# The scatter of expert rows: one plain fp32 product in place of two fp32r passes

### What does this kernel compute?

```python
# D_MODEL 2048, SEQ 256, 16 experts of width 512 in 4 groups
def _hier_moe(h, ...):
    g_probs = softmax(hf @ w_group_router + b_group_router)
    p_g, g_idx = lax.top_k(g_probs, 1)
    ...
    top_v, top_i = lax.top_k(e_sel, 2)                 # two experts of one group for each token
    w_pair = p_g * jax.nn.softmax(top_v, axis=-1)
    combine = sum(one_hot(expert_ids, 16) * w_pair[..., None], axis=1)
    a = jnp.einsum('nd,edf->nef', hf, w_gate)
    v = jnp.einsum('nd,edf->nef', hf, w_up)
    act = jax.nn.silu(a) * v * combine[:, :, None]
    return jnp.einsum('nef,efd->nd', act, w_down)

def reference(x, ...):
    h = _rmsnorm(x, g_mix); u = h @ w_in
    ... pooled windows and a 2-D Fourier transform of u give mixed ...
    x = x + mixed @ w_out
    h2 = _rmsnorm(x, g_ffn)
    x = x + _hier_moe(h2, ...)
    return _rmsnorm(x, g_final)
```

### What does the change do?

`scatter` makes one product with `expert` and `put_t` in plain fp32. ScalarE copies each block from PSUM once; VectorE's subtraction, its semaphore and the wait for the two-deep buffers are gone, and `expert` holds all four blocks of a pair. The same is done in the loop for further rounds, which the inputs here don't enter.

```diff
-        put_t = sb("put_t", [COLS, TURN_PAIRS, SEQ], f32r)
+        put_t = sb("put_t", [COLS, TURN_PAIRS, SEQ])
...
-        expert_hi = sb("expert_hi", [COLS, 2, BLK], f32r)
-        expert_lo = sb("expert_lo", [COLS, 2, BLK], f32r)
+        expert = sb("expert", [COLS, NB, BLK])
...
             def scatter(i, n, t, dst):
 
-                rows = put_t[:, i, t * P:(t + 1) * P]
-                nc.tensor.matmul(dst[:, :], rows, expert_hi[:, n % 2], start=True, stop=False)
-                return nc.tensor.matmul(dst[:, :], rows, expert_lo[:, n % 2], start=False, stop=True)
+                return nc.tensor.matmul(dst[:, :], put_t[:, i, t * P:(t + 1) * P], expert[:, n], start=True, stop=True)
 
             def first_sums(pair, n):
 
-                pe.wait_ge(down_lo, pair * NB + n + 1)
+                pe.wait_ge(rows_out, pair * NB + n + 1)
...
-                            pe.wait_ge(down_lo, pair * NB + n + 1)
+                            pe.wait_ge(rows_out, pair * NB + n + 1)
...
                     used(pair, 4 * NB + (n // 2 + 1) * FC - 1)
-                    if n >= 2:
-                        act.wait_ge(swap_full, order[("sum", pair, n - 2, TC - 1)] + 1)
-                    nc.scalar.copy(expert_hi[:, n % 2], bank[2 + n][:, :]).then_inc(down_hi, 1)
+                    nc.scalar.copy(expert[:, n], bank[2 + n][:, :]).then_inc(rows_out, 1)
...
-            def low_of(n):
-
-                return nc.vector.tensor_tensor(expert_lo[:, n % 2], bank[2 + n][:, :], expert_hi[:, n % 2].bitcast(f32),
-                                               ALU.subtract)
-
...
-            def rest_out(pair, n):
-
-                dve.wait_ge(down_hi, pair * NB + n + 1)
-                low_of(n).then_inc(down_lo, 1)
-
...
             def first_half(pair):
 
-                rest_out(pair, 0)
-                rest_out(pair, 1)
                 for n in range(2):
...
             def second_half(pair):
 
-                rest_out(pair, 2)
-                rest_out(pair, 3)
                 for t in range(TC):
```

More of the change, by code:

```diff
@@ L222, in build @@
         act_ready = sem("act_ready")
-        down_hi = sem("down_hi")
-        down_lo = sem("down_lo")
+        rows_out = sem("rows_out")
         last_full = sem("last_full")
@@ L232, in build @@
         more_act = sem("more_act")
-        more_hi = sem("more_hi")
-        more_lo = sem("more_lo")
+        more_rows = sem("more_rows")
         more_squares = sem("more_squares")
@@ L786, in more_turn @@
                     for n in range(NB):
-                        pe.wait_ge(more_lo, (turn * TURN_PAIRS + i) * NB + n + 1)
+                        pe.wait_ge(more_rows, (turn * TURN_PAIRS + i) * NB + n + 1)
                         for t in range(TC):
@@ L977, in more_turn @@
                         act.wait_ge(slot_free[s], turn * LAPS + spent[s] + j // MORE_SLOTS + 1)
-                        if n >= 2:
-                            act.wait_ge(more_full, turn * len(more_uses) + more_order[("sum", i, n - 2, TC - 1)] + 1)
-                        nc.scalar.copy(expert_hi[:, n % 2], bank[2 + n][:, :]).then_inc(more_hi, 1)
+                        nc.scalar.copy(expert[:, n], bank[2 + n][:, :]).then_inc(more_rows, 1)
             with act.If(more > 1):
@@ L1395, in more_turn @@
                     for n in range(NB):
-                        dve.wait_ge(more_hi, pair * NB + n + 1)
-                        low_of(n).then_inc(more_lo, 1)
                         for t in range(TC):
```

### What did one profiled run look like?

How to read it: one execution, slowest core, us unless ns; L and a number is a source line. 1 busy time by engine, 2 the same in 40 slices (tenths; PEclk the granted TensorE clock), 3 DMA queues, 4 the chain that set the end, 5 groups by cost and what they waited for, 6 DMA issues and landing times.

```text
span 725.3 us, 7291 instructions
## 1 busy us (share of the span) xinstructions
PE 653.8 (90%) x3060; PEld 352.5 (49%) x3060; DVE 226.0 (31%) x367; ACT 142.7 (20%) x214; POOL 18.7 (3%) x16
## 2 busy tenths in 40 slices
PE   5999999999998998999899999898887989898692
PEld 4887889887775542333343333343222434332231
DVE  2644537355556411302311401511210231040024
ACT  3563435344442002001000100100100100010024
POOL 0000000010103000000000000000000000000002
PEclk9999999999999999999999999999999999999995
DMA  9999751156858399999999999999999999999983
GB/s 314 300 351 302 287 175 58 63 206 230 325 191 319 109 381 423 384 388 396 422 416 381 422 421 378 423 422 413 395 422 418 410 420 422 408 419 422 413 324 118
DMA packets 61076, 244.63 MB, mean 337 GB/s; under 512 B 7280, under 2 KB 9584, under 8 KB 44528
## 3 DMA queue, kind: packets, MB, share of 16 engines
q1 hardware_dynamic: 60368, 243.86, 85.8%
q10 hardware_dynamic: 672, 0.26, 0.2%
HBM read 242.01 MB, written 2.10 MB: 337 GB/s over the span
## 4 chain that ended last, share of the span: by engine, by line
PE 69%; DMA 12%; SPq 8%; DVE 5%; ACT 3%; issue 1%; ACTq 0%; DVEq 0%
PE bank L620 19%; PE bank L648 14%; DMA slot<-in_w_up 11%; SPq L378 8%; PE bank L433 8%; PE bank L435 8%; PE bank L434 8%; PE bank L664 3%; PE bank L587 2%; PE bank L665 2%; PE bank L589 1%; PE bank L504 1%; PE bank L513 1%; DVE xs L1271 1%; DMA gmix<-in_g_mix 1%
## 5 line engine op out<-in xcount | busy, mean ns | idle before, releaser
L620 PE MATMUL bank<-slot,picked 128*64 128x512 f32 x1024 | 227.0, 595 | 18.3 <-DMA slot<-in_w_up 10.3
L620 PEld LDWEIGHTS bank<-slot,picked 128*64 128x64 f32 x1024 | 74.1, 137 | 160.4 <-issue 159.7
L648 PE MATMUL bank<-slot,act_cols 128*64 128x512 f32 x512 | 118.8, 612 | 4.3 <-ACT act_cols L924 3.4
L1066 DVE TENSOR_TENSOR w_lo<-slot,w_hi 128x1024 fp32r<-128x1024 f32 x64 | 80.9, 1266 | 94.1 <-ACT w_hi L828 93.8
L433 PE MATMUL bank<-w_hi,tr_hi 128*128 128x512 f32 x256 | 101.9, 398 | 1.2 <-DVE w_lo L1066 1.2
L435 PE MATMUL bank<-w_hi,tr_lo 128*128 128x512 f32 x256 | 100.3, 392 | 0.0
L434 PE MATMUL bank<-w_lo,tr_hi 128*128 128x512 f32 x256 | 100.0, 391 | 0.0
L828 ACT CAST w_hi<-slot 128x1024 fp32r<-128x1024 f32 x64 | 67.0, 1048 | 94.6 <-PE bank L435 94.6
L648 PEld LDWEIGHTS bank<-slot,act_cols 128*64 128x64 f32 x512 | 35.2, 139 | 73.4 <-issue 64.4
L1260 DVE SCALAR_TENSOR_TENSOR act_rows<-bank,slot_scale,silu 128x512 f32<-128x512 f32 x8 | 6.0, 750 | 191.2 <-ACT silu L920 191.2
L433 PEld LDWEIGHTS bank<-w_hi,tr_hi 128*128 128x128 f32 x256 | 48.2, 188 | 16.4 <-DVE w_lo L1066 3.5
(11 more groups left out here) (131 smaller groups left out, 344.3 us busy)
## 6 DMA issues: line engine op xcount, KB each, us to landing
slot<-in_w_gate SPq DMA_DIRECT2D x64, 1024.0 KB, 21.6
slot<-in_w_up SPq DMA_DIRECT2D x64, 1024.0 KB, 20.9
slot<-in_w_down SPq DMA_DIRECT2D x64, 1024.0 KB, 19.7
slot<-in_w_out SPq DMA_DIRECT2D x16, 1024.0 KB, 5.1
slot<-in_w_in SPq DMA_DIRECT2D x15, 1024.0 KB, 11.9
xs<-in_x SPq DMA_DIRECT2D x4, 512.0 KB, 9.4
out_y<-slot SPq DMA_DIRECT2D x4, 512.0 KB, 3.7
slot<-in_w_in SPq DMA_DIRECT2D x2, 512.0 KB, 7.6
```

Of the source, the lines that this page charges most:

```text
L620: last = nc.tensor.matmul(bank[which][e * CAP:(e + 1) * CAP, :], picked[:, kk, at:at + CAP], slot[slabs[e]][:, k * BLK:(k + 1) * BLK], sta ...
L648: last = nc.tensor.matmul(bank[2 + 2 * half + n][e * CAP:(e + 1) * CAP, :], act_cols[:, c, e * CAP:(e + 1) * CAP], slot[s][:, at:at + BLK] ...
L1066: nc.vector.tensor_tensor(w_lo[:, h], slot[j % MIX_SLOTS][:, h * HALF:(h + 1) * HALF], w_hi[:, h].bitcast(f32), ALU.subtract).then_inc(lo_ ...
```

### What were the times without the change?

| | |
|---|---|
| time, median of 3 runs | 728.36 us (725.26 to 730.07) |
| profiled execution: its time, its span | 727.15 us, 725.3 us |
| TensorE busy (matmul) | 653.8 us, 90% |
| VectorE busy, ScalarE busy | 226.0 us (31%), 142.7 us (20%) |
| DMA, mean over the span | 337 GB/s, 244.63 MB |
| scatter, L664 and L665 | 64 passes each |
| subtraction L1265, copy L956 | 20.7 us and 17.3 us busy, 32 of each |
| chain that ended last | PE 69%, DMA 12%, SPq 8%, DVE 5%, ACT 3% |

### What was expected?

TensorE was taken to pace the expert stage from 242 to about 476 us, weight loads after that. Gains of 2.4 us early and 0.7 us in the tail, about 3.1 us, gave 725.2 us, range 721.5 to 728.8.

### What happened to the run time?

The edit hardly moved the run time (+0.39%).

The change made the kernel slower by about 2.8 us: 730.22 us (727.91 to 731.98) against 727.45 us, medians of 20 runs each, ratio 1.0039 with a 95% interval of 1.0029 to 1.0049. The prediction had forecast 725.2 us. Ratios with an interval are formed from all runs of both kernels and need not equal the quotient of the medians.

A forecast was written before the change was run, and what follows sets the result against it.

The forecast's parts named there:

- the price of the product: Scatter on TensorE: one plain fp32 product of 512 columns takes 0.44 to 0.45 us, replacing two passes of 0.23 us each.
- The other side: Scatter products take 0.86 us instead of 0.44, adding 27 us of TensorE: about 742 us; slower by over 1%: 0.05.
- The tail term: At the kernel's end: the last subtraction, 0.70 us on the chain, goes wholly.
- the early term: First four pairs, paced by TensorE: slots 4 to 5 us earlier, of which the loads take in 2.4 us.

### Why was the prediction wrong?

The forecast was a gain of about 3.1 us, 725.2 us with a range of 721.5 to 728.8; the kernel lost 2.8 us and took 730.22 us. The main cause: one plain fp32 product with 128 weight columns and 512 columns to stream takes TensorE 0.96 us, and the high and low fp32r passes together took 0.46 us back to back. Between the down products two plain products took 1.91 us where two pairs of passes, the first pass longer, took 1.12 us. That is 0.4 us a product, 25 us of TensorE for 64 products; its busy time rose by 24.3 us. All but about 5 us of it is hidden, and the gain from the removed subtraction does not pay for that rest. Measured apart: with two fp32r passes and no subtraction the kernel took 0.26% less than before, with the plain product and the subtraction kept 0.85% more, with both changes 0.39% more (2.8 us).

**The step that failed: the price of the product.** The prediction held TensorE's own work to be unchanged. It took 0.23 us for a plain fp32 product of 256 columns, from 15 rows in 3.40 us, and so 0.44 to 0.45 us for 512 columns, equal to the two passes. It counted records of the trace as products. The whole group that it read from:

```profile
L504 PE MATMUL bank<-mid,slot x32: 379/379/383, 115.8 to 122.5; 128*128 128x256 f32 x32
```

There are 32 records, and the loops there (4 groups, 2 halves, 2 chunks) make 16 products. Each plain fp32 product has two records, so one of 256 columns took 0.45 us, and by this one of 512 takes an estimated 0.9 us. The changed kernel shows the same: 128 records for 64 products. The fp32r lines show one record each, 64 and 64 for 64 high and 64 low passes. The Trainium skill, "FP8 and Floating Point Precision", section "TensorE Precision Notes", says that true fp32 takes 4 passes through the array. This trace agrees: 0.96 us is about four times the 0.23 us of one fp32r pass.

**The other side had the right mechanism and the wrong size.** The prediction named a dearer product as the strongest way to a loss, with 0.86 us a product, 27 us in all and 742 us as the time, and gave a loss of over 1% a chance of 0.05. The price was close; 742 us was far too much. Three things took it back. First, the adds hide behind the longer products: at the end of a pair, copy, subtraction, four scatters and the waits for the adds took 4.2 us before (297.75 to 301.96 us), and copy and scatters take 4.5 us after (299.29 to 303.82 us): 0.3 us more, though four products alone cost 2 us more and only 0.7 us of subtraction went. The four products between the down products have nothing to hide behind, and cost 0.8 us for each two. So a pair costs 1.5 to 1.9 us, not 8 x 0.4 to 0.5, 3.2 to 4 us. Second, where the loads set the pace, TensorE's slack took up the lag: waits for gate and up weights fell from 18.3 to 7.8 us, and a lag of 5.0 us at the fourth pair was gone at the sixth. Third, the subtraction's 0.7 us at the very end went, and the last three products cost nothing more there: they took 2.86 us at a granted clock of 1.00, the six passes before them 2.94 us at 0.50. All four kernels whose last scatters are passes fell to 0.50 in them, and all four with plain products there stayed at 1.00 in them; what decides it is not shown.

**What did not go back.** In the last pair no waiting is left to give. With plain products in this pair alone the scatters between the down products took 3.8 us, against 2.25 us with two passes everywhere, and the kernel took 0.42% more. In the profiled execution of the changed kernel a lag of 2.0 us was also left at the last transposes: it had come back by 1.8 us between the sixth and the seventh pair, where TensorE had waited for weights for only 0.7 us before.

**The subtraction's value.** It was forecast at 2.4 us early and 0.7 us in the tail. The tail term held: with two fp32r passes and no subtraction the last scatter started 0.51 us behind the start of its copy and not 1.18 us. That kernel gained 1.9 us in all (0.3 to 3.6 us by its interval, which does not rule out the forecast 3.1 us), but its profile shows the early term too large. It gained 0.7 us in each of the first two pairs, where 1.0 to 1.2 us were forecast. The forecast let the first add wait behind the second subtraction; before, that subtraction ended at 299.66 us and the add started at 299.89 us, at the end of its scatter, so only the first subtraction was on the way. Then the loads could not follow: the lead was 0.45 us at the fourth pair and 0.2 us at the eighth, and the waits for gate and up weights rose from 18.3 to 24.8 us.

**The clock was a suspect and is not the cause.** In the profile of the changed kernel the granted clock fell to 0.50 (1.2 GHz of 2.4) from 692.8 to 696.2 us, behind the wait for silu and transposes, and the first 40 records of the last pair's down products took 10.50 us in place of 8.80 us. Filler products in such gaps, in both kernels, kept the clock at 1.00 there, and the two still differed by 0.47% (1.0034 and 0.9987 of the kernel before). The changed kernel was no faster with them (730.67 us, 730.22 us without).

**What stays open.** Plain products in the first four pairs alone cost 0.56% over two passes, in the last pair alone 0.42%, and in all pairs 0.65%; the intervals of the ratios, about 0.2% on each side of each, do not settle how it is split. Some profiled executions reached the expert stage 1.3 to 1.9 us later than others, with the granted clock at 0.50 near 237 and not near 232 us, ahead of anything that the change touches; how often that happens in each kernel was not measured. Why the clock falls behind some gaps and not behind others was not tried beyond the fillers.

### What carries over to other kernels?

Before a price is read from a line of the trace, divide its count by the number of calls that the source makes: a plain fp32 product leaves two records. Where one factor is a 0/1 matrix, a high and a low fp32r pass can do the work of one plain fp32 product, here for 0.46 us of TensorE in place of 0.96 us (128 weight columns, 512 streamed), and a subtraction on an engine with time to spare was cheap against that. When TensorE and the loads pace a stage by turns, as here, work added to TensorE costs in full only where no wait for loads follows it: look at the last pair first.

### What did the runs show of the hardware?

In the down products, plain fp32 products with 64 weight columns write the two halves of a bank's partitions in alternation. Each moved the chain on by 0.44 us (40 records in 8.80 us, two records a product), and one with 128 weight columns by 0.96 us. Two narrow products take 0.88 us, nearly as long as one wide one, so it seems that they run side by side; no run tried them apart. Either way the 0.44 us of a narrow product are no price for a wide one.

Gaps of 1 to 2 us ahead of the transposes were followed by 3.4 us at half the clock (0.50) in some pairs and not in others. With one or two products of 384 columns in them, the profiles show one such fall in the expert stage, near 280 us, where before there were two and after five.
